# The mixer's projections as three products of rounded parts

## The edit

The mixer's projections, except the two of the keys (`kx`, `kc`, which stay in float32 on a float32 copy of the activations), become sums of three float32r products. Each activation (x, ctx, the two branch outputs, the merged one) is stored as a rounded high part and a low part, the difference. The weights come in pieces of 1 MB into the low half of a ring slot; ScalarE casts the high part into the other half, GpSimd writes the low part over the raw weights. The four gate columns are computed as 16 x 256 and turned. The last projection goes column half by column half; its second column half waits in the arena, and the experts' first loads move behind. ScalarE's casts for the branches and the last projection stand behind the spectra's steps.

```diff
-EXPERT_RING = (2, 3, 5, 6)
-EXPERT_ARENA = {0: 11264, 1: 17424, 4: 7168, 7: 0}
+EXPERT_RING = (0, 1, 3, 4)
+EXPERT_ARENA = {2: 7168, 5: 11264, 6: 17424, 7: 0}
...
+        def split_slot(v, unit, i):
+
+            h = v.shape[1] // 2
+            size = h * v.shape[2]
+            split_slots.append(len(slots))
+            slots.append(([((0, size), v[:, 0:h]), ((size, size), v[:, h:])], U.at(unit, i)))
...
         for i in range(4):
             ada_slot(0, i)
-        S_KC = in_slot(ML0 + 512, "kc", 1)
+        S_KC = len(slots)
+        slots.append((w_cols(w_in, ML0 + 512, 512), U.at("kc", 1)))
         ada_slot(1, 0)
-        S_V = in_slot(ML0 + 1024, "vc", 1)
-        ada_slot(1, 1)
-        ada_slot(1, 2)
-        S_Q = in_slot(ML0, "q", 1)
-        ada_slot(1, 3)
+        S_V = len(slots)
+        for h in range(2):
+            split_slot(by_k(w_in)[:, 4 * h:4 * h + 4, ML0 + 1024:ML0 + 1536], "vc", 1)
+        S_Q = in_slots(ML0, ("q0", 0), ("q1", 0))
+        for i in range(1, 4):
+            ada_slot(1, i)
         S_HY = []
         for i in range(3):
-            S_HY.append(in_slot(512 * i, f"hy{i}", 1))
+            S_HY.append(in_slots(512 * i, (f"hy{i}", 0), (f"hy{i}", 1)))
             ada_slot(2, i)
-        S_O = in_slot(ML0 + 1536, "o", 1)
+        S_O = in_slots(ML0 + 1536, ("o", 0), ("o", 1))
         ada_slot(2, 3)
...
             for n, (parts, last) in enumerate(slots):
                 if n >= RING:
+                    if n == S_OUT:
+                        sp.wait_ge(s["unit_done"], U.at("yo1", 1) + 1)
+                        for h in range(2):
+                            sp.dma_start(part(N_PRE + h, 0, arena),
+                                         by_k(a["w_out"][0])[:, 4 * h:4 * h + 4, 512:D]).then_inc(s["out_landed"], 16)
                     sp.wait_ge(s["unit_done"], slots[n - RING][1] + 1)
                 load(n, parts)
...
+            sp.wait_ge(s["unit_done"], U.at("bra3", 1) + 1)
             expert_load(0, 0)
-            sp.wait_ge(s["unit_done"], U.at("yo1", 1) + 1)
             expert_load(0, 1)
-            sp.wait_ge(s["unit_done"], U.at("bra3", 1) + 1)
+            sp.wait_ge(s["merged_ready"], 4)
             expert_load(0, 2)
+            sp.wait_ge(s["unit_done"], U.at("out1", 1) + 1)
             expert_load(0, 3)
-            sp.wait_ge(s["merged_ready"], 4)
             expert_load(0, 4)
-            sp.wait_ge(s["unit_done"], U.at("out1", 2) + 1)
-            expert_load(0, 5)
             sp.wait_ge(s["unit_done"], U.at("out1.last") + 1)
-            expert_load(0, 6)
-            expert_load(0, 7)
+            for c in range(5, XRING):
+                expert_load(0, c)
...
+            def low_parts(m0, m1):
+
+                for m in range(m0, m1):
+                    n = split_slots[m]
+                    pool.wait_ge(s["pre_hi"], m + 1)
+                    low, high, raw = (v.rearrange("p k c -> p (k c)") for v in (part(n, 0), part(n, 1), part(n, 0, ring)))
+                    for q in range(4):
+                        c = slice(512 * q, 512 * q + 512)
+                        ins = g.tensor_tensor(low[:, c], raw[:, c], high[:, c].bitcast(F32), ALU.subtract)
+                    ins.then_inc(s["pre_lo"], 1)
...
+            def high_part(n):
+
+                m = cast[0]
+                assert split_slots[m] == n
+                cast[0] += 1
+                if n < N_PRE:
+                    arrived(act, n)
+                else:
+                    act.wait_ge(s["out_landed"], 32)
+                A.copy(part(n, 1), part(n, 0, ring if n < N_PRE else arena)).then_inc(s["pre_hi"], 1)
...
-            raw("hy1", 2, 4, 8)
-            raw("hy2", 2, 8, 10)
+            raw("hy1", 2, 4, 8, S_HY[2])
+            high_part(S_HY[2] + 1)
+            raw("hy2", 2, 8, 10, S_O)
+            high_part(S_O + 1)
             ada_row(2, 2)
...
                 merge_gates(f"mergeB{o}", 1, 12 + 2 * o)
+                for n in ((S_MERGE + 7, S_BR, S_BR + 1, S_BR + 2), (S_BR + 3, N_PRE, N_PRE + 1, S_OUT, S_OUT + 1))[o]:
+                    high_part(n)
...
+            dve.wait_ge(s["x_high"], 1)
+            tt(hx_pair[1], modulated, hx_pair[0].bitcast(F32), ALU.subtract).then_inc(s["x_split"], 1)
...
+                high, low = (v[:, 2 * c:2 * c + 2].rearrange("p c t -> p (c t)") for v in merged_pair)
+                link(tt(mtmp[:, 2], mtmp[:, 0], mtmp[:, 1], ALU.add))
+                link(V.tensor_copy(high, mtmp[:, 2]))
+                tt(low, mtmp[:, 2], high.bitcast(F32), ALU.subtract).then_inc(s["merged_ready"], 1)
...
-            def gemm_N(name, i, w, width, xT, t, nk=KD, made=None):
+            def split_T(name, i, n, pair, nk=KD, c0=0):
 
                 b = open_unit(name, i)
-                for q in range(nk):
+                pe.wait_ge(s["pre_hi"], split_slots.index(n) + 1)
+                high, low = part(n, 1), part(n, 0)
+
+                for j in range(2):
+                    o = b[:, j * T:(j + 1) * T]
+                    c = slice(c0 + j * P, c0 + (j + 1) * P)
+                    for q in range(nk):
+                        mm(o, high[:, q, c], pair[0][:, q], q == 0, False)
+                        mm(o, high[:, q, c], pair[1][:, q], False, False)
+                    if j == 0:
+                        pe.wait_ge(s["pre_lo"], split_slots.index(n) + 1)
+                    for q in range(nk):
+                        ins = mm(o, low[:, q, c], pair[0][:, q], False, q == nk - 1)
+                close(ins)
+
+            def split_N(name, i, n0, pair, t, made=None, between=None):
...
+                    w = part(n0 + q // 4, 1)[:, q % 4]
+                    mm(b[:], pair[0][:, q, c], w, q == 0, False)
+                    mm(b[:], pair[1][:, q, c], w, False, False)
+                for q in range(KD):
+                    if q % 4 == 0:
+                        pe.wait_ge(s["pre_lo"], split_slots.index(n0 + q // 4) + 1)
+                    ins = mm(b[:], pair[0][:, q, c], part(n0 + q // 4, 0)[:, q % 4], False, q == KD - 1)
                 close(ins)
...
-            for t in range(2):
-                for n in range(2):
-                    arrived(pe, S_OUT + n)
-                    if t + n == 2:
-                        turn_out(0)
-                    gemm_N("out1.last" if t + n == 2 else "out1", 0 if t + n == 2 else 2 * t + n, slot(S_OUT + n, 8, 512), 512, merged, t, KD,
-                           s["merged_ready"] if n + t == 0 else None)
+            for n in range(2):
+                for t in range(2):
+                    if n + t == 2:
+                        split_N("out1.last", 0, S_OUT + 2, merged_pair, 1, between=lambda: turn_out(0))
+                    else:
+                        split_N("out1", 2 * n + t, S_OUT + 2 * n, merged_pair, t, s["merged_ready"] if n + t == 0 else None)
...
-    nc = bacc.Bacc("TRN2", target_bir_lowering=False, num_devices=1)
+    nc = bacc.Bacc("TRN2", target_bir_lowering=False, num_devices=1, dynamic_dma_scratch_size=4096)
```

More of the change, by code:

```diff
@@ L176, in plan_units @@
     u.add("vx", 2)
+    u.add("vc", 2)
+    u.add("mgT", 1)
+    u.add("q0", 1, "A")
+    u.add("mgate", 1)
+    u.add("q1", 1, "A")
     u.add("ada1.1", 1)
-    u.add("vc", 2)
-    u.add("mgate", 1)
     u.add("ada1.2", 1, "A")
-    u.add("q", 2, "A")
     u.add("ada1.3", 1)
@@ L379, in kernel_program @@
         hFp = (parts(0, NF), parts(NF * T, NF))
-        relbuf = arena[0:AH, 28712:29096]
+        hx_pair = (hT_r[:].rearrange("p (k t) -> p k t", k=KD), hT_low[:].rearrange("p (k t) -> p k t", k=KD))
+        modulated = region(17424, KD, T)
+        hc_pair = (parts(15376, KD), parts(17424, KD))
+        z_pair = (parts(9216, 4), parts(10240, 4))
+        yb_pair = (parts(25640, 4), parts(27688, 4))
+        merged_pair = (parts(0, KD), parts(2048, KD))
+        wg_pair = tuple(wg_parts[:, KD * 16 * i:KD * 16 * (i + 1)].rearrange("p (k c) -> p k c", k=KD) for i in range(2))
+        gT = arena[0:16, 7680:8192]
         distmask = arena[0:AH, 21536:21920]
+        relbuf = distmask
         onehot = arena[0:32, 21920:22304]
@@ L474, in kernel_program, with by_k, in_slots @@
+        def by_k(w):
+            return w.rearrange("(k p) c -> p k c", p=P)
+        def in_slots(c0, *last):
+            first = len(slots)
+            for i, (unit, j) in enumerate(last):
+                split_slot(by_k(w_in)[:, :, c0 + 256 * i:c0 + 256 * i + 256], unit, j)
+            return first
         for i in range(4):
             ada_slot(0, i)
-        S_KC = in_slot(ML0 + 512, "kc", 1)
+        S_KC = len(slots)
+        slots.append((w_cols(w_in, ML0 + 512, 512), U.at("kc", 1)))
@@ L486, in kernel_program @@
             ada_slot(2, i)
-        S_O = in_slot(ML0 + 1536, "o", 1)
+        S_O = in_slots(ML0 + 1536, ("o", 0), ("o", 1))
         ada_slot(2, 3)
-        S_MERGE = [in_slot(MERGE0 + 512 * i, name, j) for i, (name, j) in
-                   enumerate((("mergeA1", 0), ("mergeA3", 0), ("merge0", 1), ("mergeB1", 0)))]
```

(138 more changed lines are left out.)

70 lines of the change are left out of this document (35 added, 35 removed).

## What the kernel has to compute

```
def first_block(...):                      # 256 tokens, 1024 channels, float32
    hc = modulate(rmsnorm(ctx, g), ada_c[0], ada_c[1])
    pc = hc @ w_in[:, ML_START:MERGE_START] + b_in[...]       # keys, values, gates of the context
    _, ctx_state = mlstm_branch(pc, ...)
    hx = modulate(rmsnorm(x, g), ada_x[0], ada_x[1])
    x = x + ada_x[2] * token_mixer(hx, ..., ctx_state)
    hx2 = modulate(rmsnorm(x, g2), ada_x[3], ada_x[4])
    x = x + ada_x[5] * expert_choice_ffn(hx2, ...)            # 16 experts, 24 MB of weights each
    return rmsnorm(x, final_norm_g)

def token_mixer(h, ...):
    p = h @ w_in + b_in                                       # 1024 x 5648
    y_a = hyena_branch(p[..., :ML_START], ...)                # long convolutions as spectra
    y_b, _ = mlstm_branch(p[..., ML_START:GATE_START], p[..., GATE_START:MERGE_START], ...)
    g_a, g_b = split(sigmoid(p[..., MERGE_START:]))
    return (g_a * (y_a @ w_branch_hy) + g_b * (y_b @ w_branch_ml)) @ w_out
```

## Baseline

| stretch (us) | what | PE busy (us) | PE clock | DMA share | ACT busy | POOL busy |
|---|---|---|---|---|---|---|
| 64 to 100 | keys of x and of the context | 35.68 of 36 | 1.00 | 0.72 | 9.88 | 0.00 |
| 100 to 127 | values, gates | 27.00 of 27 | 0.99 | 0.13 | 0.00 | 0.00 |
| 127 to 160 | modulation, queries | 33.00 of 33 | 0.80 | 0.65 | 7.92 | 0.00 |
| 160 to 222 | modulation, hyena's projections | 62.00 of 62 | 1.00 | 0.58, 0.62 | 11.22 | 0.00 |
| 222 to 290 | output gate, states, heads, merge gates | 66.99 of 68 | 1.00 | 0.48, 0.32 | 25.40 | 0.00 |
| 290 to 380 | spectra, last merge gates | 86.54 of 90 | 1.00 | 0.31, 0.20, 0.35 | 7.19 | 2.14 |
| 380 to 412 | branches, start of the last projection | 31.77 of 32 | 1.00 | 0.70 | 2.42 | 0.00 |
| 412 to 450 | last projection's end, routing | 30.54 of 38 | 0.73 | 0.61 | 4.70 | 0.00 |
| 450 to 480 | first experts | 25.08 of 30 | 0.80 | 1.01 | 2.23 | 0.00 |

### Its profile

One profiled execution on the slowest core, in us unless ns is written; L12 is line 12 of the kernel. 1 busy time (PEld: TensorE's weight loads), 2 busy tenths in 40 slices (PEclk: granted clock), 3 DMA queues, 4 the chain that ended last, 5 costly groups with the idle time before them and its releaser, 6 DMA issues.

```text
span 2536.2 us, 30870 instructions
## 1 busy us (share of the span) xinstructions
PE 2198.5 (87%) x13028; PEld 1545.3 (61%) x13028; DVE 730.0 (29%) x1464; ACT 649.2 (26%) x789; POOL 859.4 (34%) x213
## 2 busy tenths in 40 slices
PE   7999998777667667677766999999999999999998
PEld 3577874433322222222325887887887888788887
DVE  5233433111111111111113253543322152544231
ACT  1122301000000000000002443644443443553542
POOL 1000000000000000000004764777887855677786
PEclk8989998778877787777778999999999999999999
DMA  9465326999999999999995643565655744456653
GB/s 330 151 224 200 114 105 251 428 428 428 429 428 429 428 428 429 428 428 429 428 427 209 228 138 112 166 178 195 209 185 180 251 143 133 133 175 199 192 190 133
DMA packets 236509, 679.90 MB, mean 268 GB/s; under 512 B 8767, under 2 KB 152922, under 8 KB 211130
## 3 DMA queue, kind: packets, MB, share of 16 engines
q1 hardware_dynamic: 233584, 672.40, 69.7%
q0 software_dynamic: 2208, 5.49, 0.8%
q10 hardware_dynamic: 618, 0.59, 0.1%
HBM read 673.85 MB, written 4.59 MB: 267 GB/s over the span
## 4 chain that ended last, share of the span: by engine, by line
PE 65%; DMA 28%; DVE 3%; ACT 2%; issue 1%; POOL 1%; SPq 0%; DVEq 0%; ACTq 0%
PE bank L1788 63%; DMA arena_sb<-w_exp 17%; DMA ring_sb<-w_exp 10%; PE bank L1791 1%; DVE arena_sb L1060 1%; POOL ring_parts L732 1%; DMA ring_sb<-w_ada 1%; ACT ring_parts L925 1%; DVE x_sb L1063 0%; DVE bank L1063 0%; DVE bank L1060 0%; DVE sm_sb L1559 0%; DMA ring_sb<-w_ffn_gate 0%; DMA ring_sb<-w_in 0%; SPq L612 0%
## 5 line engine op out<-in xcount | busy, mean ns | idle before, releaser
L732 POOL TENSOR_TENSOR ring_parts<-ring_sb,ring_parts 128x2048 fp32r<-128x2048 f32 x186 | 848.2, 4578 | 1366.9 <-ACT ring_parts L925 1366.5
L1788 PE MATMUL bank<-arena_sb 128*32 128x256 f32 (+9 forms) x3038 | 432.7, 560 | 138.9 <-DMA arena_sb<-w_exp 117.8
L1788 PE MATMUL bank<-ring_sb,arena_sb 128*32 128x512 f32 (+2 forms) x2336 | 307.8, 617 | 142.0 <-DMA ring_sb<-w_exp 136.6
L1788 PE MATMUL bank<-arena_parts,ring_parts 128*128 128x256 f32 (+1 forms) x2288 | 426.1, 334 | 0.0
L1788 PEld LDWEIGHTS bank<-arena_sb 128*32 128x32 f32 (+3 forms) x3038 | 193.7, 155 | 342.3 <-DMA arena_sb<-w_exp 156.5
L925 ACT CAST ring_parts<-ring_sb 128x2048 fp32r<-128x2048 f32 x186 | 349.8, 1886 | 189.8 <-DMA ring_sb<-w_in 62.2
L1788 PEld LDWEIGHTS bank<-arena_parts,ring_parts 128*128 128x128 f32 x2288 | 359.3, 188 | 48.6
L1060 DVE TENSOR_TENSOR arena_sb<-bank,arena_sb 128x512 f32<-128x512 f32 (+5 forms) x245 | 144.7, 611 | 800.6 <-PE bank L1788 686.6
L1788 PE MATMUL bank<-hT_parts,ring_parts 128*128 128x256 f32 (+1 forms) x1632 | 322.1, 340 | 0.5 <-POOL ring_parts L732 0.4
L1788 PEld LDWEIGHTS bank<-ring_sb,arena_sb 128*32 128x32 f32 (+1 forms) x2336 | 89.6, 127 | 348.4 <-DMA ring_sb<-w_exp 215.8
L1788 PEld LDWEIGHTS bank<-hT_parts,ring_parts 128*128 128x128 f32 x1632 | 261.1, 188 | 38.6 <-POOL ring_parts L732 1.7
(11 more groups left out here) (223 smaller groups left out, 1075.0 us busy)
## 6 DMA issues: line engine op xcount, KB each, us to landing
arena_sb<-w_exp SPq DMA_DIRECT2D x96, 2048.0 KB, 35.6
ring_sb<-w_exp SPq DMA_DIRECT2D x96, 2048.0 KB, 35.6
ring_sb<-w_in SPq DMA_DIRECT2D x112, 1024.0 KB, 5.4
ring_sb<-w_ada SPq DMA_DIRECT2D x24, 1024.0 KB, 12.0
ring_sb<-w_ffn_gate SPq DMA_DIRECT2D x22, 1024.0 KB, 5.3
ring_sb<-w_ffn_up SPq DMA_DIRECT2D x22, 1024.0 KB, 5.4
ring_sb<-w_ffn_down SPq DMA_DIRECT2D x22, 1024.0 KB, 4.8
ring_sb<-w_ret_proj SPq DMA_DIRECT2D x16, 1024.0 KB, 5.7
```

Source lines behind the costliest of these rows:

```text
L732: g.tensor_tensor(low, half(n)[0], high.bitcast(F32), ALU.subtract).then_inc(s["lo_ready"], 1)
L1788: return M.matmul(o, l, r, start=first, stop=last)
```

## Expected

TensorE was taken to bound the mixer, and weights the experts behind it. Cheaper products and gates free 55 us of TensorE's time; with 11 us allowed for waits, 44 us less remain: 2505 us, range 2487 to 2534.

## Timing with the edit

The edit saved 1.3% of the run time.

The changed kernel took 2511.86 us (median of 4 runs, 2510.7 to 2512.99) against 2545.05 us before (4 runs, 2533.9 to 2552.08): ratio 0.9874, 95% interval 0.9834 to 0.9913. A second set of runs on one chip gave 2510.64 us against 2549.43 us, 0.9842 (0.9817 to 0.9866). So it is 33 to 39 us faster. The profiled execution of the kernel before (2538.04 us) lies 7 to 11 us under the medians of its kernel, so between the two profiled executions the span falls by only 26.5 us, from 2536.2 to 2509.7 us. That is the part which the traces can place.

A forecast was written before the change was run, and what follows sets the result against it.

The forecast's parts named there:

- a gain of the mixer passes on to the end: Behind the mixer: the experts' weight stream starts from the mixer's end, so what the mixer saves should pass on.
- The price of the products: Mixer projections on TensorE: three products at 341 and 652 ns replace float32 at 443 and 875 ns, saving 36 + 14 us.
- The step that failed: 28 weight pieces, each 1.9 us of ScalarE and 4.6 us of GpSimd, on engines mostly idle in the mixer.
- The allowance for waits: 11 us for waits: at the values, where a ScalarE cast stands behind an evacuation, and at the last projection.
- The gates: The mixer's gate columns on TensorE: time falls from 11 us to about 6.
- The way to a slower kernel: Transfer, cast, low part in the open, ring holding half: 3 us at 28 pieces, net 29 us more, 2578 us; slower 0.06.

## Review

### Why the prediction was right in its direction and range, and where its sum was off

The forecast was 2505 us, 44 us less than before, between 2487 and 2534 us; measured were 2511.86 us, 33 us less (ratio 0.9874, 0.9834 to 0.9913), and 39 us less in a second set of runs.

**What made the kernel faster** is the price of the projections' products on TensorE, which bounds the mixer. With float32 products put back and GpSimd's low parts almost left out in both, the stretch from the values to the router took 308.3 us; with three rounded products it took 270.6 us: 37.7 us. With the low parts in full, as the change has them, the same exchange of the products was worth 28.7 us in the traces (314.9 against 286.2 us) and 26.5 us in the medians (2537.16 against 2510.64 us).

**That a gain of the mixer passes on to the end** held. The mixer's stretch became 28.1 us shorter, and the span 26.5 us; what lies behind the mixer took 2128.0 us before and 2129.3 us after.

**The price of the products was mis-sized.** The forecast took 341 ns for three 256-column products and 652 ns for three 512-column ones, from places in the second block where such products ran, and 443 and 875 ns for the float32 ones: 36 + 14 = 50 us. In the mixer they cost 359 and 700 ns against 434 and 869 ns, so 352 x 0.075 + 64 x 0.169 = 37 us, which is what the exchange of the products gave without GpSimd in the way (37.7 us). The 443 ns came from a group over 520 us that included a stretch at a lower clock; at the full clock the row gives 434. The 341 and 652 ns came from dividing 5 us by the number of records seen in it (44 and 23), and this number includes records that an edge of the window cuts: those 44 run over 5.44 us. From one start to the next it is 120 and 227 ns there, so three products cost 360 and 680 ns in the second block. The 256-column products therefore cost in the mixer what they cost there; the 512-column ones are about 3% slower (233 against 227 ns), and why stays open. GpSimd doesn't slow TensorE's products: with its work almost left out the 96 products of one projection still fill 11.5 us.

The Trainium skill states, in "FP8 and Floating Point Precision", TensorE Precision Notes, that a true float32 product takes four passes through the array. The trace comes near it: 434 ns against 120 ns for one rounded product of the same shape, 3.6 times.

**The step that failed** is that ScalarE's casts and GpSimd's low parts (the differences between the raw and the rounded weights) would cost nothing, as both engines "are mostly idle here". ScalarE's casts cost nothing that the traces show. GpSimd's low parts cost 15.6 us of the mixer in the traces (286.2 against 270.6 us) and 18.5 us in the medians (2510.64 against 2492.14 us), though TensorE hardly ever waited for a low part. They hold VectorE: eight scalings ahead of the heads went from 1.66 to 6.75 us, VectorE's busy time in the mixer from 115.60 to 165.64 us, and TensorE then waited for VectorE's results, 11.3 us in four places, all of which vanish when GpSimd computes 16 of 2048 columns. The rest of the 15.6 us is TensorE being busy 4.3 us longer (271.38 against 267.04 us) for as good as the same products; part of that falls where the granted clock dropped behind such a wait, 0.92 between 260 and 283 us where it was 1.00 without the low parts. An idle engine isn't free to use if another engine on the path shares something with it.

The Trainium skill has this rule, in "SBUF — State Buffer", Who interferes with whom: VectorE and GpSimd share a pair of ports to SBUF as an exclusive lock, and a VectorE instruction with two SBUF inputs, or a copy, cast or scaling in a two-port mode, blocks against a GpSimd instruction that reads SBUF, while one with at most one SBUF input outside those modes does not. The trace agrees: of VectorE's large groups in the mixer, four that work from SBUF alone took 1.6 to 2.5 times as long (849 against 484 ns, 1703 against 693 ns), and the group that reads PSUM and one SBUF tile took the same (483 and 482 ns).

**The allowance for waits** was 11 us, the right order, but for another reason and in other places. It was put at the values, where a cast would stand behind an evacuation, and at the last projection. At the values there was no wait: TensorE was busy with rounded products for 22.39 of 22.40 us. At the last projection there were 2.3 us, and the other waits came at the first head, the normed heads, the second spectrum and the branches.

**The gates** fell from 10.8 us to 5.6 us, as forecast (11 to about 6), but not by fewer or shorter products alone. In the kernel before, the gates' stretch ran at a mean granted clock of 0.64, and the modulation and queries behind it at 0.86, as the view of stretches shows for TensorE alone (us, busy, clock, share and GB/s of DMA):

```profile
123.50:134.30 10.80, 10.80 (x65) 0.64 0.92 321
134.30:154.80 20.50, 20.50 (x98) 0.86 0.41 142
```

In the changed kernel the 22.7 us from the gates to the end of the queries and modulation ran at 1.00 throughout. Gates, order and clock together are what the new order brings without the new products: 314.3 us before against 308.3 us with float32 products and almost no low parts.

**The account of the traces**: 6.0 us from the order and the gates, 37.7 us from the products, less 15.6 us for the low parts, is 28.1 us. The medians give the same 38 to 39 us for the products (2531.01 against 2492.14 us, low parts almost left out in both) and 18.5 us for the low parts, but 18.4 us for the order and the gates (2549.43 us before against 2531.01 us with float32 products and almost no low parts). So by the medians half of the products' gain is lost to the low parts, and what the order and the gates brought makes up for it. The 7 to 11 us by which the kernel before has its medians over its profiled execution are in no trace here; where they lie, and with them most of what the order brought, stays open.

**Partly luck.** That the time fell within 7 us of the forecast rests on errors that cancel. The products brought 13 us less than forecast, and the low parts, put at nothing, cost 15.6 to 18.5 us. Against this stood 11 us kept for waits in other places, and 18.4 us in the medians from the order and the gates, of which the forecast had 5.

**The way to a slower kernel** that the forecast named, transfer, cast and low part following one another in the open at each of 28 pieces, didn't come about: no wait of TensorE in the mixer names the ring's transfers, and GpSimd is named for 0.2 us in one of the two traces of the change.

### What to carry to other kernels

Before work is given to GpSimd, look at what VectorE does in the same stretch: with operands in SBUF its instructions can take twice as long, and what this costs is the wait of the engine that needs VectorE's next result, not GpSimd's own time. A cheaper product on the bounding engine makes all that it covered visible, so the same side work cost 6.6 us under long products and 16 to 19 us under short ones. Take the price of an instruction from a stretch that holds it alone at the full clock, and from one start to the next: a count in a short window includes what its edges cut, which here made 120 ns look like 114.

### What the hardware showed that was not expected

- VectorE's delay isn't in proportion to its own work: a sum over 8 columns went from 0.17 to 1.12 us, about one GpSimd subtraction of 512 columns (1.24 us). The delay goes the other way too: GpSimd's eight subtractions took 11.6 us (1.49 us each) beside the splits of the merged activations, and 5.0 us for four (1.26 us each) where VectorE did little.
- In the kernel before, a stretch of small products (16 columns of gate weights) kept TensorE busy without a pause for 10.8 us and yet was granted a mean clock of 0.64. Between 130 and 140 us it was 0.50, the lower of the two levels (1.2 GHz), the last 5 us of that in the products behind the gates.
